# A ninth place for layer 1's expert weights in a two-layer hybrid MoE kernel

**Profiler page.** The page is one execution under the profiler, slowest core; times in us unless marked ns, Lnnn a source line. Parts: engine busy times, 40 slices in busy tenths (PEclk is TensorE's granted clock), DMA queues, the critical chain, the costliest instruction groups (busy, mean ns, idle before and its releaser), DMA issues.

```text
span 1268.9 us, 13672 instructions
## 1 busy us (share of the span) xinstructions
PE 1091.5 (86%) x5217; PEld 578.2 (46%) x5233; DVE 488.7 (39%) x889; ACT 239.1 (19%) x449; POOL 234.0 (18%) x235
## 2 busy tenths in 40 slices
PE   3899989799975999999993999998868599779992
PEld 0446455466443444444551544455544355434441
DVE  0436669452034222212226683336632433222212
ACT  2114122564032000000014321110011201000001
POOL 0201023000113533323013020000001455431001
PEclk9799989999987999999996999997759699999997
DMA  9723149803435799998989532130046399999972
GB/s 349 247 69 133 66 170 333 294 2 157 175 133 208 296 412 412 410 415 331 414 351 363 177 107 92 67 133 1 1 200 259 114 363 412 412 417 418 424 317 114
DMA packets 72861, 309.79 MB, mean 244 GB/s; under 512 B 10285, under 2 KB 12525, under 8 KB 55627
## 3 DMA queue, kind: packets, MB, share of 16 engines
q1 hardware_dynamic: 61627, 291.10, 58.7%
q0 software_dynamic: 10288, 14.37, 3.3%
q10 hardware_dynamic: 864, 3.15, 0.6%
HBM read 308.41 MB, written 15.34 MB: 255 GB/s over the span
## 4 chain that ended last, share of the span: by engine, by line
PE 72%; DMA 12%; DVE 8%; ACT 3%; issue 3%; SPq 1%; POOL 1%; ACTq 0%; DVEq 0%; POOLq 0%
PE psum L1949 10%; DMA arena<-in_moe_w 9%; PE psum L1952 9%; PE psum L1310 8%; PE psum L1215 7%; PE psum L1984 6%; PE psum L582 5%; PE psum L1979 4%; PE psum L574 3%; PE psum L402 2%; PE psum L1323 2%; PE psum L1561 1%; PE psum L1560 1%; PE psum L892 1%; PE psum L1095 1%
## 5 line engine op out<-in xcount | busy, mean ns | idle before, releaser
L2065 POOL DMA_INDIRECT arena<-hdram,idxl x128 | 129.0, 1008 | 269.5 <-DVE arena L2024 175.0
L2039 DVE TENSOR_TENSOR arena<-arena,psum 128x512 f32<-128x512 f32 x32 | 22.0, 688 | 278.3 <-PE psum L1949 148.9
L1310 PE MATMUL psum<-arena,ring 128*128 128x512 f32 (+1 forms) x256 | 97.8, 539 | 0.0
L1949 PE MATMUL psum<-arena 128*64 128x256 f32 x736 | 82.8, 381 | 7.1 <-DMA arena<-in_moe_w 5.8
L1949 PE MATMUL psum<-ring,arena 128*64 128x256 f32 x672 | 77.4, 387 | 12.2 <-DVE arena L2024 8.6
L1215 PE MATMUL psum<-ring,arena 128*128 128x512 f32 x192 | 85.2, 606 | 1.5 <-ACT arena L1200 1.5
L1952 PE MATMUL psum<-ring,arena 128*128 128x512 f32 x176 | 78.4, 603 | 5.7 <-DVE arena L2024 4.9
L1239 POOL TENSOR_TENSOR xres<-xres,arena 128x512 f32<-128x512 f32 x12 | 15.2, 1269 | 349.6 <-DVE arena L1228 349.6
L402 PE MATMUL psum<-ring,spad 128*32 128x512 f32 x384 | 57.9, 730 | 24.9 <-DMA ring<-in_w_mod 17.9
L2007 ACT ACTIVATE arena<-psum 128x512 f32<-128x512 f32 x32 | 19.1, 597 | 283.1 <-PE psum L1979 175.2
L582 PE MATMUL psum<-ring,arena 128*128 128x512 f32 (+1 forms) x192 | 69.0, 522 | 0.0
(11 more groups left out here) (383 smaller groups left out, 1513.3 us busy)
## 6 DMA issues: line engine op xcount, KB each, us to landing
arena<-in_moe_w SPq DMA_DIRECT2D x48, 2048.0 KB, 14.9
ring<-in_moe_w SPq DMA_DIRECT2D x48, 2048.0 KB, 14.2
ring<-in_w_mod SPq DMA_DIRECT2D x24, 2048.0 KB, 8.7
ring<-in_od_w_in SPq DMA_DIRECT2D x6, 2048.0 KB, 8.6
ring<-in_ev_w_in SPq DMA_DIRECT2D x3, 2048.0 KB, 12.9
arena<-ydram SPq DMA_DIRECT2D x6, 1024.0 KB, 7.0
ring<-in_ev_w_out SPq DMA_DIRECT2D x2, 2048.0 KB, 9.9
ring<-in_od_w_out SPq DMA_DIRECT2D x2, 2048.0 KB, 8.0
```

The lines of the kernel that those rows point to most:

```text
L1310: mm = pe.matmul(bank(bk, tok.stop - tok.start), w[:, k, P * (b % 4):P * (b % 4) + P], hT[:, k, tok], start=k == 0, stop=k == KD - 1)
L1949: mm = pe.matmul(psum[64 * g:64 * g + 64, hbank(e, j), 0:256], xT[b][:, k, 0:64], w[:, k, 256 * g:256 * g + 256], start=k == 0, stop=k == ...
L2065: pool.indirect_dma_start(xq[e % NX][:, 256 * g:256 * g + 256], None, xrows(l), bass.IndirectOffsetOnAxis(ap=idxl[:, g, e:e + 1], axis=0), ...
```

**Starting point.**

| what | value |
|---|---|
| time, median of 3 runs | 1279.18 us (1278.51 to 1283.7) |
| the profiled execution's own time | 1270.76 us |
| its span | 1268.9 us |
| PE (TensorE matmul) busy | 1091.5 us, 86% |
| PEld (weight load) busy | 578.2 us, 46% |
| DVE (VectorE) busy | 488.7 us, 39% |
| DMA moved | 309.79 MB, mean 244 GB/s |
| share of the chain that ended last | PE 72%, DMA 12%, DVE 8% |
| arena<-in_moe_w loads | 48, 2048 KB each, median 14.9 us from issue to landing |
| ring<-in_moe_w loads | 48, 2048 KB each, median 14.2 us from issue to landing |

**Task.**

```python
def moe(h, router_w, router_b, w1, w3, w2):
    ...
    gates = (jax.nn.one_hot(eidx, N_EXPERTS, dtype=jnp.float32) * w[..., None]).sum(-2)
    out = jnp.zeros(h.shape, jnp.float32)
    for e in range(N_EXPERTS):
        a = jax.nn.silu(h @ w1[e]) * (h @ w3[e])
        out = out + gates[..., e:e + 1] * (a @ w2[e])
    return out.astype(h.dtype)

def reference(...):
    for l in range(DEPTH):
        with_ctx = l < DEPTH - 1
        ...
        x_lat = x_lat + g_m * m_lat
        h_lat = rmsnorm(x_lat, norm_ffn[l]) * (1.0 + sc_f) + sh_f
        x_lat = x_lat + g_f * moe(h_lat, router_w, router_b, moe_w1[l], moe_w3[l], moe_w2[l])
        if with_ctx:
            ...
    return x_lat
```

**Modification.** Layer 1 gets nine places, layer 0 keeps eight. The tiles that hold the residual rows and the norm weights of the mixers are laid side by side, so that the context's rows (the first two row tiles) and the norm weights make up 4096 columns in one piece, which serves as the ninth place. In layer 1 load i goes there when i % 9 is 8. Its first load waits for what the first arena loads wait for, and is issued with them. The loads of the overflow rounds go to three slots of the arena, no longer to the ring.

```diff
-MSLOT = 8
+MSLOT = (8, 9)
...
-    xres = sb("xres", [P, NT, D])
+    wide = sb("wide", [P, D + SSD_IN + 640 + NT * D])
+    hnorm = wide[:, 0:D]
+    ssdn = wide[:, D:D + SSD_IN]
+    qkw = wide[:, D + SSD_IN:D + SSD_IN + 640].rearrange("p (h n) -> p h n", h=10)
+    xres = wide[:, D + SSD_IN + 640:].rearrange("p (t n) -> p t n", t=NT)
+    mixer_slot = wide[:, 128:128 + 4096]
...
-    IN_RING = 3 * E * (MSLOT - len(ARENA_SLOTS)) // MSLOT
+    def beside_ring(l, i):
+        return i % MSLOT[l] in ARENA_SLOTS or i % MSLOT[l] == 8
+
+    IN_RING = sum(not beside_ring(0, i) for i in range(3 * E))
...
     def home(l, i):
 
-        if i % MSLOT in ARENA_SLOTS:
-            j = i % MSLOT - ARENA_SLOTS[0]
-            return aslots[j], S(f"a_ready{j}"), 16 * (3 * E // MSLOT * l + i // MSLOT + 1)
+        if i % MSLOT[l] == 8:
+            return mixer_slot, S("mixer_slot"), 16 * (i // MSLOT[l] + 1)
+        if i % MSLOT[l] in ARENA_SLOTS:
+            j = i % MSLOT[l] - ARENA_SLOTS[0]
+            return aslots[j], S(f"a_ready{j}"), 16 * (3 * E // MSLOT[0] * l + i // MSLOT[l] + 1)
...
     def ring_pos(l, i):
-        return MOE_BASE[l] + sum(j % MSLOT not in ARENA_SLOTS for j in range(i))
+        return MOE_BASE[l] + sum(not beside_ring(l, j) for j in range(i))
...
     def arena_free(l, i):
 
-        if i >= MSLOT:
-            name, n = used_by_moe(l)[i - MSLOT]
+        if i >= MSLOT[l]:
+            name, n = used_by_moe(l)[i - MSLOT[l]]
             return S(name), n
         return (S("o_done"), 1) if l == 0 else (S("cat_ready"), NT + 2)
...
-        free = arena_free(l, i) if i % MSLOT in ARENA_SLOTS else free_wait(ring_pos(l, i))
+        free = arena_free(l, i) if beside_ring(l, i) else free_wait(ring_pos(l, i))
...
         for i, kind, e in MOE_ORDER:
-            if i in ARENA_SLOTS:
+            if i < MSLOT[l] and beside_ring(l, i):
                 sp_moe_load(l, i, kind, e)
...
-    XPOS = [MOE_BASE[l] + IN_RING for l in range(2)]
+    xslots = [aslots[j] for j in (0, 1, 3)]
...
-                dst = ring[:, (XPOS[l] + i) % NSLOT, :].rearrange("p (k n) -> p k n", k=src.shape[1])
+                dst = xslots[i].rearrange("p (k n) -> p k n", k=src.shape[1])
```

More of the change, by code:

```diff
@@ L104, in hybrid_program @@
     brd = sb("brd", [P, 8 + 8])
-    ssdn = sb("ssdn", [P, SSD_IN])
-    qkw = sb("qkw", [P, 10, 64])
-    hnorm = sb("hnorm", [P, D])
     stat = sb("stat", [P, 64])
@@ L2111, in used_in_ring @@
     def used_in_ring(l):
-        return [use for i, use in enumerate(used_by_moe(l)) if i % MSLOT not in ARENA_SLOTS]
+        return [use for i, use in enumerate(used_by_moe(l)) if not beside_ring(l, i)]
     used += used_in_ring(0)
@@ L2167, in sp_moe @@
         for i, kind, e in MOE_ORDER:
-            if i not in ARENA_SLOTS:
+            if i >= MSLOT[l] or not beside_ring(l, i):
                 sp_moe_load(l, i, kind, e)
@@ L2239, in body @@
             for j in range(2):
-                w = slot(XPOS[l] + j, 512)
+                w = xslots[j].rearrange("p (k n) -> p k n", k=KD)
                 for k in range(KD):
@@ L2248, in body @@
             pe.wait_ge(extra(l, "atout"), n + 1)
-            w = slot(XPOS[l] + 2, D, KF)
+            w = xslots[2].rearrange("p (k n) -> p k n", k=KF)
             for half in range(2):
```

**Outcome.** The edit saved 0.54% of the run time.

The changed kernel took 1270.67 us (median of 5 runs, 1270.54 to 1275.64), the kernel before 1279.18 us (median of 5 runs, 1276.37 to 1283.7). The ratio is 0.9946, with a 95% interval from 0.9924 to 0.9968. Measured again in a later session it was 0.9965 (0.9944 to 0.9985). One load of 5.05 us out of 1279 would be a ratio of 0.996, inside both intervals.

A forecast was written before the change was run, and what follows sets the result against it. Weight transfers were taken to bound layer 1's experts from about 1020 to 1229 us; one load fewer there gave 1279.2 - 5.05 = 1274.1 us, with nothing priced for the other parts, range 1271.0 to 1278.0.

The forecast's parts named there:

- What bounds the stage: Layer 1's expert weights, about 1020 to 1229 us: transfers set the pace, DMA full, TensorE with gaps, following after 1211.40.
- The main cause: Layer 1's ninth place: one 2.097 MB load leaves the DMA-full stretch, so all later loads land about 5.05 us earlier.
- The step that failed: Layer 1 from about 1020 us: DMA already full, load 9 starts where load 8 did, later loads about 5.05 us earlier.
- The time: Whole kernel: 1274.1 us, 0.4% less; chances: faster by over 0.5% 0.26, within 0.5% 0.69, slower by over 0.5% 0.05.
- The clock: TensorE in layer 1: fewer gaps might keep its clock up, 0.97 from 1100 to 1150; extra gain, no size given.
- The rival: Layer 1's start: fifth early load delays ring loads 5.05 us and the first expert; 1284.2 us; slower by over 0.5%: 0.05.
- the fifth early load: Layer 1's first load to the ninth place, issued at about 937 us behind the four early loads of 935.20.

**Why the prediction was right, and where it was not.**

**What bounds the stage.** The prediction said that weight transfers set the pace of layer 1's experts up to the last of them, and that TensorE only follows. That held. In the changed kernel the chain of waits goes through a weight transfer up to 1211.25 us and only then through TensorE's last steps, as before (1211.40). It is put too widely for the start: up to 1084 us in the kernel before, and 1083 in the changed one, TensorE works off the weights fetched ahead (busy 10.00 of 10 us from 1030 to 1040) and the chain goes through its matmuls, while DMA is full as well (414 GB/s there).

**The main cause and its size.** The gain comes from the ninth place: layer 1's experts have one weight load of 2.097 MB more behind them when the stretch begins in which DMA is full. The prediction put that at 5.05 us. Measured from expert 0's first matmul to the end of the last expert's product with w2, the stage fell from 239.8 us to 234.4 and 234.5 us in two traces, by 5.3 us. In the first 23 us both kernels move data at the same rates (177 GB/s over 12 us and 203 over 11 before, 176 and 202 after), and behind that both are full (413 and 414 GB/s), so the load that was fetched ahead is the difference. With the kernel before left as it is and one load of the full stretch cut to 64 of its 4096 columns per partition, the stage fell by 4.7 us. With the new placement and the new overflow slots but eight places, the ratio to the kernel before was 0.9997 (0.9977 to 1.0017). So the place brings the gain, and what was changed around it neither gives nor takes.

Of the rate the Trainium skill says, in "DMA: Bandwidth & Descriptors", section "Where 436 GB/s comes from", that transfers from HBM to SBUF are bound at about 358 GB/s by the HBM side, below a port limit of 435. The 358 is one core's share where two cores divide 716 GB/s; here one core ran alone, and its loads ran at 413 to 414 GB/s for 177 us, above that share and below the port limit. An estimate by the page's 358 would make one load 5.9 us instead of 5.05.

**The step that failed: where the full stretch begins.** The prediction said that DMA is full from about 1020 us on, and that load 9 starts where load 8 started, with all later loads behind it in one piece. It read this from a trace that was an exception. In that trace the signal of expert 0's last w3 matmul came as the matmuls ended, at 1020.5. In the six other traces in which expert 0 takes the narrow form (the changed kernel's two, the second of the kernel before and three of variants of the two) it came 5.6 to 6.1 us after their modelled end. The load that waits for this signal is late, TensorE idles and its granted clock falls to half (1.2 instead of 2.4 GHz) for 6.8 us (1024.5 to 1031.3 us in the changed kernel's first trace), expert 1's signals come later for it, and DMA has holes until 23 us after expert 0's first matmul. In the stage this costs 6.6 us: 239.8 us in the usual trace of the kernel before, 233.2 in the exception. The forecast of the size came through because the loss stands in both kernels and the ninth place is filled ahead of it. The prediction hadn't looked at this, so that part was luck.

**What the failed step would have got wrong.** By it, a ninth place that is filled only when expert 0's w1 has been used brings nothing. Measured, a kernel with just that altered had a ratio of 0.9959 (0.9936 to 0.9982) and a stage shorter by 4.0 us: the extra load ran in the hole, at 417 GB/s over 11 us in which the kernel before moved 203. The 1.3 us missing to the 5.3 stay open; they may lie in part in expert 0's w1 signal, which came 7.9 us after the first matmul there, against 5.7 in the kernel before. What counts is one load more before DMA is full, whenever that is.

**The time.** The forecast of 1274.1 us, with a range of 1271.0 to 1278.0, stood 5.1 us below the median before. Measured were 8.5 us less at first (1279.18 to 1270.67) and 5.6 us less in the repetition (1278.43 to 1272.84), with intervals of the ratio that both hold 0.996, the ratio of the forecast. The first median, 1270.67, lies 0.3 us below the range, and its ratio of 0.9946 is a gain of just over 0.5%, to which the prediction had given a chance of 0.26; the repetition, 1272.84 and 0.9965, lies within the range and within 0.5%. More than the 5.3 us of the stage can't be traced to the change, so the rest of the 8.5 us stays open. Single executions also differ ahead of the stage: expert 0 starts between 1008.8 and 1011.5 us in four traces and between 1010.6 and 1013.4 in the other four. From 897 to 906 us TensorE's granted clock was full in the first four (both of the changed kernel, the first of the kernel before, the one with one load cut) and half in the other four, among them the second of the kernel before and the one with the ninth place filled only after expert 0's w1. Kernels with eight places show both, and so do kernels with nine, so nothing here points to the change.

**The clock.** The prediction left room for a gain if fewer gaps kept TensorE's clock up. The granted clock over the 177 us of the full stretch did rise, from 0.98 to 1.00. But TensorE waits for transfers there from 1084 us on, and the stage fell by little more than the price of the load; no gain from it is shown.

**The rival.** The strongest way to a slower kernel was that the fifth early load pushes the ring's loads back and delays expert 0. It did not: the first ring load went out 52.6 us ahead of expert 0's first matmul in the kernel before and 52.7 in the changed one, and in no trace did expert 0's first matmul wait for a weight: it waited for VectorE's transpose of the rows.

**What to carry to other kernels.**

In this kernel, where transfers are full nearly to the end of the stage, one more place was worth one load's time because it could be filled before they became full, and the load's bytes by the rate of that stretch gave its price (5.05 us, measured 5.3). Read where the full stretch begins from more than one trace: here the first one hid a loss of 6.6 us that six of the seven comparable traces have, and comparing it with the first trace of after would have said that nothing was gained. Compare stages from a common event (here expert 0's first matmul), not spans, when executions differ ahead of the stage by more than the change is worth.

**What the hardware showed that was not expected.**

The signal of the last matmul of the narrow form (two groups of 64 columns side by side, 64 pieces over 9.1 us) came 5.6 to 6.1 us after its modelled end for expert 0 of layer 1, in six of seven traces. Two engines that wait for it saw it, here in the second trace of the kernel before: VectorE's multiply began at 1027.23 and SyncE's load went out at 1027.1, with the matmuls' modelled end at 1021.46. For some later narrow experts of these traces, between about 1055 and 1106 us, the same signal was 1.0 to 1.9 us late; for experts 1 and 2 and for those behind 1106 us it came within 0.2 us. In layer 0, whose experts 12 to 15 are narrow, and in the first trace of the kernel before, none was late; with expert 0 in the full form its signal came within 0.1 us. Why is open. The ends of matmuls are modelled, so it may be the matmuls themselves that ran longer than the records say. The signal came 14.7 to 15.2 us after the first matmul, near the 14.3 us that the 64 pieces would take at half clock throughout (an estimate: twice the 7.13 us that 64 such pieces took at full clock). Against that stands the granted clock: in the second trace of the kernel before it was full from 1016.4 to 1026.6 us, and in each of the six traces it fell to half 0.4 to 0.9 us before the signal, behind records that show TensorE idle.

The Trainium skill, in "TensorE: Matmul & The Clock Gate", section "The cost: per-tile semaphore tail", gives a formula for the time from packed matmuls to their signal, which for 16 tiles with one increment is given as 126 ns measured. The trace without the lateness agrees with a tail of that order (0.1 us from the modelled end to VectorE's start); the 5.6 to 6.1 us of the others are far outside it, so that tail doesn't explain them.
